# Routing over 136 candidate pairs by exclusive or, and the latent attention by pairs of heads with three score buffers

### What is the reference?

```python
proj = x @ w_in                      # stick q,k,v | latents | rotary key | two gates
o_a = stick_breaking_attend(...)     # 8 heads x 64, strictly causal
s = (q_nope . k_nope + q_pe . k_pe) * 96 ** -0.5          # latent attention ("mla"), 8 heads
p = softmax(where(k_pos // 64 <= q_pos // 64, s, -1e30)); o_b = p @ v
h = layer_norm(ALPHA * x + (sig(g_a) * (o_a @ w_oa) + sig(g_b) * (o_b @ w_ob)) @ w_out)
# experts: 8 heads, two sets of 128 sub-keys, 128 * 128 experts
s1, i1 = top_k(s[:, :, 0], 16); s2, i2 = top_k(s[:, :, 1], 16)
cand_s = s1[..., :, None] + s2[..., None, :]              # 16 x 16 pairs
cand_i = i1[..., :, None] * 128 + i2[..., None, :]
top_s, top_pos = top_k(cand_s, 16); experts = take_along_axis(cand_i, top_pos)
g = softmax(top_s); act = gelu(u[experts] . h); ff = sum(g * act * v[experts])
y = layer_norm(ALPHA * h + ff)
```

### What does the change do?

1. The routing keeps 136 of the 256 pairs: the 8 best of the first set with all 16 of the second, and ranks 9 to 16 of the first with the best of the second. (A pair of rank above 8 in the first and above 1 in the second has at least 17 pairs that are no worse.) Step 3 makes them with two instructions. Steps 4 to 7 run on 136 columns.
2. The look-up of the indices is by exclusive or: step 7 also joins each index with a key of its rank (two small instructions), step 8 takes position shifted by 7, exclusive or the keyed index, over 16 x 17 (two instructions), step 9 takes the minimum over 17, step 10 masks the low seven bits. That replaces shift and mask of the position, the comparison, the product and the sum over 512 columns. A route has 12 steps, not 13.
3. In mla_attend there are three score buffers and three buffers of turned probabilities. PE issues scores of n+2, then the transposes of n, then, every second item, the values of the pair n-2, n-1. The transposes go through one bank of 512 columns, so an item with over four key tiles is transposed and copied in two parts. The values are the weights now (64 columns), the probabilities move (128 columns), and the two heads of a pair write the two halves of the output partitions. The output comes out turned: ACT copies it to obT.
4. The factor -MLA_SCALE goes into the query gains (one small DVE instruction in mla_project), the mask writes +1e30, and DVE takes a minimum. L1370 falls away.
5. The division by the row sums moves to the start of merge_norm: PE transposes the reciprocals (one per tile), ACT copies them, PE spreads them over the partitions with 8 matmuls before the first use of obT, and DVE multiplies the four slices of obT.
6. The batch of rows beside mla_attend is 1, not 2.

```diff
-    STAGE_OPS = (2, 4, 2, 3, 1, 2, 1, 1, 2, 1, 1, 1, 1)
-    SOFTMAX_AFTER, INDEX_AFTER = 6, 12
+    STAGE_OPS = (2, 4, 2, 4, 1, 2, 1, 3, 2, 1, 1, 1)
+    SOFTMAX_AFTER, INDEX_AFTER = 6, 11
...
-((1, "mla"), 18, 2, 4, 34)
+((1, "mla"), 18, 1, 4, 34)
...
-((2, "mla"), 25, 2, 5, 70)
+((2, "mla"), 25, 1, 5, 70)
...
         if n == 7:
-            return [v.max_index(pos[:, 8:16], top[:, 8:16], cand2[:])]
+            return [v.max_index(pos[:, 8:16], top[:, 8:16], cand2[:]),
+                    v.tensor_tensor(self.keyed[:, :, 0:TOPK], besti[:], self.m["ranks"][:], ALU.bitwise_or),
+                    v.tensor_scalar(self.keyed[:, 1, TOPK:], besti[:, 1, 0:1], FIRST << 7, None, ALU.bitwise_or)]
         if n == 8:
-            return [v.tensor_scalar(self.ab[:, 0, :], pos[:], 4, None, ALU.logical_shift_right),
-                    v.tensor_scalar(self.ab[:, 1, :], pos[:], 15, None, ALU.bitwise_and)]
+            return [v.scalar_tensor_tensor(self.apart[:, x], pos[:].unsqueeze(2).broadcast_to([P, TOPK, TOPK + 1]), 7,
+                                           self.keyed[:, x, :].unsqueeze(1).broadcast_to([P, TOPK, TOPK + 1]),
+                                           ALU.logical_shift_left, ALU.bitwise_xor) for x in range(2)]
         if n == 9:
+            return [v.tensor_reduce(self.pick[:].rearrange("p x k -> p (x k)"), self.apart[:].rearrange("p x k j -> p (x k) j"), AX, ALU.min)]
...
# mla_attend, PE
+            scores(0)
+            scores(1)
+            for n in range(N + 1):
+                if n + 2 < N:
+                    scores(n + 2)
+                if n < N:
+                    pe.wait_ge(p_done, n + 1)
+                    for y, part in enumerate(parts(i)):
+                        if n or y:
+                            pe.wait_ge(t_copied, copies_before[n] + y)
+                        for x, (off, rows, vt) in enumerate(part):
+                            mm = nc.tensor.transpose(tp[0:rows, P * x:P * x + r], p[n % 2][0:r, off:off + rows], m["ident"][0:r, 0:r])
+                        mm.then_inc(t_done, 1)
+                k = n - 1
+                if k >= 0 and k % 2:
+                    for x, (off, rows, vt) in enumerate(tiles):
+                        for par in range(2):
+                            mm = nc.tensor.matmul(op[half[par], P * (h // 2):P * (h // 2) + r], f["mv"][0:rows, vt, first:first + HD],
+                                                  pT[(k - 1 + par) % 3][0:rows, P * x:P * x + r], start=(x == 0), stop=(x == len(tiles) - 1),
+                                                  skip_group_check=True)
...
# merge_norm, PE, before the second half of j = 0
+                    if j == 0 and i == 1:
+                        pe.wait_ge(ri_copied, 1)
+                        for q in range(4):
+                            for par in range(2):
+                                pick = m["ident"][0:HEADS, 2 * q + par:2 * q + par + 1].broadcast_to([HEADS, HD])
+                                mm = nc.tensor.matmul(ps[q][HD * par:HD * par + HD, 0:W], pick, riT[0:HEADS, :], start=True, stop=True, skip_group_check=True)
+                            mm.then_inc(spread, 1)
+                        pe.wait_ge(scaled, 4)
```

215 lines of the change are left out of this document (97 added, 118 removed).

### What does the profiler show before the change?

How to read it: one execution, slowest core, us unless ns; L and a number is a source line. 1 busy time by engine, 2 the same in 40 slices (tenths; PEclk the granted TensorE clock), 3 DMA queues, 4 the chain that set the end, 5 groups by cost and what they waited for, 6 DMA issues and landing times. The chain is left out here.

```text
span 3556.5 us, 36144 instructions
## 1 busy us (share of the span) xinstructions
PE 3036.3 (85%) x10170; PEld 1717.7 (48%) x10170; DVE 2536.0 (71%) x5041; ACT 1210.2 (34%) x3181; POOL 1558.1 (44%) x1184
## 2 busy tenths in 40 slices
PE   8979989676889895775887898999989999989988
PEld 5755745344545453433654554444444444444443
DVE  0122069887786877877867678888888888788886
ACT  0241234665533435754552322222222222222221
POOL 0000025667662288888777533333333333333330
PEclk9989999785789997997688999999999999999999
DMA  4675589666799997576678999999999999999995
GB/s 144 217 254 177 190 311 394 207 181 202 222 321 359 338 341 218 145 202 181 183 248 301 406 404 399 399 405 396 404 378 412 400 407 398 397 393 407 400 408 204
DMA packets 375912, 1098.51 MB, mean 309 GB/s; under 512 B 91712, under 2 KB 210208, under 8 KB 289568
## 3 DMA queue, kind: packets, MB, share of 16 engines
q0 software_dynamic: 165072, 751.05, 56.6%
q1 hardware_dynamic: 176800, 303.85, 24.4%
q10 hardware_dynamic: 33840, 41.30, 3.3%
HBM read 1031.97 MB, written 63.02 MB: 308 GB/s over the span
## 5 line engine op out<-in xcount | busy, mean ns | idle before, releaser
L428 POOL DMA_INDIRECT expert_rows<-in_experts,picked_index x640 | 770.9, 1204 | 1271.1 <-DVE ff_sum L583 1157.1
L571 DVE SCALAR_TENSOR_TENSOR expert_rows<-expert_rows,h_tile 128x1024 f32<-128x1024 f32 x672 | 820.1, 1220 | 256.8 <-DMA expert_rows<-in_experts,picked_index 212.4
L583 DVE SCALAR_TENSOR_TENSOR ff_sum<-expert_rows,coefficients,ff_sum 128x1024 f32<-128x1024 f32 x672 | 860.8, 1281 | 92.2 <-ACT coefficients L534 75.9
L1786 PE MATMUL dense_act_ps<-dense_hT,key_columns 128*128 128x384 f32 x2048 | 724.7, 510 | 139.5 <-DMA key_columns<-in_key_columns 128.5
L451 POOL DMA_INDIRECT gates_by_expert<-dense_gate,gate_address x384 | 680.3, 1772 | 154.7 <-issue 129.2
L1775 PE MATMUL dense_out_ps<-dense_value_rows,dense_weights 128*128 128x512 f32 x1536 | 678.9, 592 | 0.5 <-DVE dense_weights L1854 0.5
L1786 PEld LDWEIGHTS dense_act_ps<-dense_hT,key_columns 128*128 128x128 f32 x2048 | 399.4, 198 | 482.8 <-DMA key_columns<-in_key_columns 196.2
L833 PE MATMUL proj_ps<-xT,w_in_block 128*128 128x384 f32 (+1 forms) x1392 | 424.1, 468 | 40.7 <-PEq L1595 16.5
L1775 PEld LDWEIGHTS dense_out_ps<-dense_value_rows,dense_weights 128*128 128x128 f32 x1536 | 291.8, 190 | 342.6 <-issue 309.7
L833 PEld LDWEIGHTS proj_ps<-xT,w_in_block 128*128 128x128 f32 x1392 | 268.3, 193 | 195.7 <-issue 37.9
L528 ACT ACTIVATE activated<-dots 128x1 f32<-128x1 f32 (+1 forms) x631 | 124.8, 198 | 638.5 <-DVE expert_rows L571 601.5
(11 more groups left out here) (186 smaller groups left out, 3144.8 us busy)
## 6 DMA issues: line engine op xcount, KB each, us to landing
key_columns<-in_key_columns SPq DMA_DIRECT2D x128, 512.0 KB, 11.6
dense_value_rows<-in_experts SPq DMA_DIRECT2D x128, 512.0 KB
gates_by_expert<-zeros POOLq DMA_DIRECT2D x12, 2048.0 KB, 21.9
wq_half<-in_peer_wq SPq DMA_DIRECT2D x48, 512.0 KB
dense_gates<-gates_by_expert SPq DMA_DIRECT2D x128, 192.0 KB
w_in_block<-in_w_in ACTq DMA_DIRECT2D x18, 1024.0 KB
w_in_block<-in_w_in SPq DMA_DIRECT2D x18, 1024.0 KB
w_out<-in_w_out SPq DMA_DIRECT2D x24, 512.0 KB, 7.5
```

What stands on the lines that cost most here:

```text
L428: pool.indirect_dma_start(to, None, self.a["experts"], bass.IndirectOffsetOnAxis(ap=index[:, k:k + 1], axis=0)).then_inc(self.got[p % self ...
L571: dve.scalar_tensor_tensor(place, place, 1.0, self.h[n % 2][:], ALU.mult, ALU.mult, accum_out=self.dots[:, s % TOPK:s % TOPK + 1]).then_in ...
L583: dve.scalar_tensor_tensor(total, self.ring[:, p % self.RING, D:2 * D], self.coef[:, y % TOPK:y % TOPK + 1], total, ALU.mult, ALU.add).the ...
L1786: mm = nc.tensor.matmul(up[it % 2][:, 0:W], keys[it % KB][:, k, :], hTd[:, k, :], start=(k == 0), stop=(k == KC - 1))
```

### How fast was the old version?

| | |
|---|---|
| median of 3 runs | 3555.43 us (3552.13 to 3565.95) |
| the profiled execution | 3558.26 us, of which its span is 3556.5 us |
| PE busy | 3036.3 us, 85% |
| DVE busy | 2536.0 us, 71% |
| POOL busy | 1558.1 us, 44% |
| ACT busy | 1210.2 us, 34% |
| mean granted TensorE clock | 0.914 |

### What was expected?

DMA was taken to bound the dense stage, mostly DVE group 1, and POOL group 2 from mid-project through mla_attend. Group terms, with dense at 0, summed to -39 us: 3555.4 to 3516 us, 8 in 10 within 3490 to 3550.

### Faster or slower?

Run time went down by 0.9%.

The changed kernel takes 3527.7 us (median of 4 runs, 3521.7 to 3531.1) where the kernel before takes 3559.1 beside it (4 runs, 3552.1 to 3566.0): a ratio of 0.991, with a 95% interval of 0.9884 to 0.9936. That is 31 us less; the forecast was 39 less. The profiled execution, the fastest of the four, took 3521.7 us, span 3520.0, at a mean granted clock of 0.919.

A forecast was written before the change was run, and what follows sets the result against it.

The forecast's parts named there:

- The routing's price: Each of the 72 routes: 136 columns and the new look-up take 996 ns less on DVE.
- Dense at nothing, under DMA: Dense stage, 24 routes: DMA engines busy for 0.99 bound it, so less DVE work gains 0 us.
- Rival 2: DVE is the bound everywhere, in the dense stage too: 24 us there, 9 more in group 2, 3483 us; chance 0.10.
- Project and stick_attend of group 1: DVE's list ends last in project and DVE is fullest in stick_attend: 9 and 4 us less.
- mla_attend of group 0: No background there; paired values on PE, no turning and a third buffer: 9 us less, bounds 5 and 13.
- mla_attend of group 1: DVE loses 12 us, ACT gains table loads and copies, three engines nearly level: 7 us less.
- Rival 1: ACT takes over in mla_attend through 82 us of added work, 49 us of it unabsorbed: 3577 us; chance 0.10.
- mla_attend of group 2: POOL caps it, with ACT at about 155 us: 169 us, 5 less.
- POOL's floor: mla_attend of group 2: POOL's time without its waits, 157 us, plus 8 us for four more scatters, 165.
- project and stick_attend of group 2: Three scatters less and an earlier saturated part in project, 8 us less; stick_attend 2 less.
- The head of merge_norm: Division moved there costs 4.1 us, bounds 2 and 9; 3.5 us more in group 0, 1.5 and 2 in the others.
- Rival 3: Extras at merge_norm's heads run in line, 15 us more, and two-part turning costs its saving, 12: 3543 us; chance 0.20.

The follow-up runs named there:

- e6: Changed kernel with two unused minima added on DVE to each of the 24 routes beside the dense stage: 3554.7 us, dense stage 28.1 us longer.
- e10: Changed kernel with distances and their minimum left out of the 24 dense routes, less DVE work: 3519.3 us, ratio 0.9899.
- e1: New routing alone, with attention and merge of the kernel before and rows by two: 3532.0 us against 3556.5, ratio 0.9929.
- e8: Changed kernel with two unused minima added on DVE to each of the 24 routes beside group 1: 3547.4 us, 19.7 over the changed kernel.
- e5: Changed kernel with POOL's wait for the zero fill moved from mla_attend to merge_norm of group 0: 3528.9 us, ratio 0.9926.
- e3: Changed kernel with rows beside mla_attend in batches of two, as before, not one: 3515.6 us, ratio 0.9885.
- e2: New attention alone, rows one by one, with the routing of the kernel before: 3563.3 us against 3556.5, ratio 1.0013.
- e4: Changed kernel with other credits in group 2, so fewer scatters fall beside mla_project and mla_attend: 3526.2 us, ratio 0.9912.
- e12: Changed kernel with rows by two, the zero fill awaited in merge_norm, and eight rows moved from group 2 to group 1: 3511.0 us, ratio 0.987.

### Why the prediction came out near, and where it was wrong

**The routing's price: right.** 996 ns forecast, 985 measured, no term off by more than 70 ns.

**Dense at nothing, under DMA: wrong, and the largest error.** The step was to take a DMA share of 0.99 for a bound and the 895 us of POOL's waits for DVE for something that happens under it. Measured, 24 us less of DVE made the stage 16.7 us shorter, or about 14 by the middle of the ten executions. e6 shows it from the other side, e10 where it ends. Rival 2 gave the dense stage 24 for DVE's time; it was worth over half of that. Whether it counted through the ring is not shown, since the ring's waits stay in e10, where it no longer counts. The 0.99 was read on a stretch that stops 55 us before the end; over the whole stage it is 0.97. A share near one over a long stretch leaves room for 1%, which here is 15 us.

**Project and stick_attend of group 1: -13 forecast, -10.6.** The nine routes of project gave 5.3 us and not 9 (1.8 in e1; the stage wanders between 197.8 and 203.6 us with the same code). The wait at the barrier fell from 9.64 us to 7.11 only, because ACT's list took over as the last to end: in the ten kernels with the new routing and neither padding nor more rows there, DVE ended 3.0 to 5.4 us before the next stage began and PE stood for 7.11 or 7.12 us in each. e8 has the same rate of a half for that stage, and there DVE is the last again (0.7 us). stick_attend gave all of its five microseconds, as e8 confirms.

**mla_attend of group 0: -9 forecast, -3.4.** The compute did what was forecast: it ended 34.9 us into the stage (35.2 with the barrier in e5, -8.6). What the step missed is the next thing to be late, the wait of POOL for the zero fill that stands in this Block. It was hidden in the trace of before because compute ended a few us behind it: the last transfer landed at 270.8 us, and merge_norm began at 274.6.

**mla_attend of group 1: -7 forecast, -4.1.** ACT came to 95.8 us for 101 counted, with 34 loads for 33. But the hand-over between the engines was underrated, and e3 has the size: -12.2 with rows by two, so rows one by one take 8.1. Rival 1 was true here at about a third of ACT's added time; it did not decide, since ACT's added time in both groups was 58 us and not 82. (In group 2 ACT came to 127.5 us for 146 counted: the 19 us of waits between the two parts had been added as if they were work.) The prediction's own sign for this rival did appear. PE's waits for ACT's copies grew from 21.9 to 38.6 us in group 1, and in group 2, before and changed:

```profile
PE probsT_ps L1298 <- ACT probsT L1346: 26.8, 7, 6.8
```

```profile
PE mla_ps_turned L1311 <- ACT probsT L1350: 62.7, 25, 6.7
```

An activation still follows a load at once, and the loads' mean is 1283 ns in each kernel. The Trainium skill, ScalarE: Activation LUTs, section What ACT_TABLE_LOAD costs, has 2.66 us for a switch with its drain; no row of these kernels shows the drain. Over all 270 loads of the changed kernel ACT's median gap is 18 ns ahead of a load and 11 ns behind it.

**mla_attend of group 2: -5 forecast, +6.4.** POOL's floor of 165 us stood. Two sizes were off: 6 scatters more and not 4, and the hole, put at 4 us, is 15.5. I laid the extra scatters to the batches of one; the traces give 58 before, 61 with the new routing alone (e1), 60 with the batches of one alone (e2), 64 with both, so the twelve steps of a route do half of it. The hole is a wait for a route's address, which ACT wrote 20 us after DVE had the numbers, because ACT's list proceeds with the foreground, one call behind. A shorter foreground did not close it. Nor is POOL the only limit: e4 has the foreground alone at 171 us, above the 169 forecast, where the prediction had put ACT at about 155. The scatters themselves cost what they did, 1763 ns each over group 2 before and 1757 after, with as many rows added beside them. The Trainium skill, SBUF — State Buffer, section Who interferes with whom, has a two-input VectorE instruction contend with a GpSimd one that reads SBUF, from which the prediction had that. The traces agree for one of the two instructions of a row only. Over group 2 of the changed kernel a scatter that overlaps an addition (L584) takes 1990 ns on average (107 of them), one that overlaps a product (L572) and no addition 1591 (34), although the product has two inputs in SBUF too, and one beside no instruction of two operands 1573 (68). Before it was 1971, 1589 and 1572. A scatter beside a product, and one that runs into an addition:

```profile
1620.00 1.26 DVE L572 SCALAR_TENSOR_TENSOR expert_rows<-expert_rows,h_tile 128x1024 f32<-128x1024 f32 x1
1620.01 1.56 POOL L452 DMA_INDIRECT gates_by_expert<-dense_gate,gate_address  x1 [0.30 <-issue]
...
1688.54 2.56 POOL L452 DMA_INDIRECT gates_by_expert<-dense_gate,gate_address  x1 [0.30 <-issue]
...
1689.60 1.28 DVE L584 SCALAR_TENSOR_TENSOR ff_sum<-expert_rows,coefficients,ff_sum 128x1024 f32<-128x1024 f32 x1
```

**project and stick_attend of group 2: -10 forecast, -9.2.** Right in size, but for reasons that cancel out: the three scatters fewer in project are beside mla_attend now, and the group as a whole has -3, within its scatter. What was booked for group 2 was -13. The prediction said that POOL bounds it and then gave it a gain from DVE all the same; e1 (-0.8) shows that less DVE time does not make the group shorter, and e4 that a shift of 18 scatters doesn't. e12 made it shorter with eight rows less, which takes work off POOL, DVE and DMA at once.

**The head of merge_norm: +3.5 forecast, +4.4 in group 0.** In the timeline of the changed kernel the spreading matmuls take 2.16 us at 288 columns and the multiplications 1.43 beside and behind them:

```profile
269.89 0.39 ACT L1540 COPY inverse_sumT<-out_ps 8x288 f32<-8x288 f32 x1 [6.30 <-PE out_ps L1497]
...
273.80 2.16 PE L1512 MATMUL out_ps<-inverse_sumT,identity 8*64 8x288 f32 x16
274.55 1.43 DVE L1574 TENSOR_TENSOR mla_outT<-mla_outT,out_ps 128x288 f32<-128x288 f32 x3 [13.90 <-PE out_ps L1512]
```

In group 1 it costs 4.9 us too (111.2 in e2), but the routing gives 4.4 there (101.9 in e1), where one was counted. Rival 3, 15 us at these heads, is refuted; its other half, that the two-part turning costs what it saves, is not borne out by mla_attend of group 1 (-4.1, and -12.2 with rows by two), but was not tested alone.

**The whole.** By the medians -39 was 8 too much, by the two profiled executions 2. Their groups show how it came about: group 0 was short of its part by 4.8 us, group 1 by 4.1 and group 2 by 10.1, and the dense stage brought 16.7 that weren't counted. The total is near because errors cancelled, which is luck and not a merit of the sum.

### What carries over to other kernels?

Price a microsecond by stage, and by the engine that bounds the whole run of stages: where one queue is full over a run of stages, a shorter neighbour moves lengths about, and a shift of its work into a stage whose DMA is full left the sum as it was (865.6 and 866.2 us). A DMA share of 0.97 to 0.99 did not make DVE's work free here; pad an engine, and shorten it, before costing its work at nothing. When a stage gets shorter, look for what else its barrier waits for: here the zero fill in group 0 and ACT's list behind project. Where one engine waits for another's result, look when the result's inputs were ready: the address was 20 us late by its place in ACT's list.

### What did the runs show of the hardware?

DVE's cost in the dense stage bends: 56 us more made it 28 longer, 26 less (from the kernel before) 17 shorter, and 27 less again 0.6; the lengths wander by up to 9 us between executions. MAX8 over 136 columns takes 300 ns for 281 over 128, and each index search or replacement is preceded by a load of the eight values of 77 to 90 ns of its own, which is as long before 256 columns as before 136. On integers a shift with an exclusive or of two operands, both broadcast, goes at 1.6 ns a column as the comparison did at 1.35: 436 ns for 272 and 691 for 512, fixed cost included. In group 2 of the changed kernel an indirect scatter of POOL takes 1.57 us beside no instruction of two operands, 1.59 beside a row's product and 1.99 on average beside a row's addition.
